# The down weights of the following expert pairs on ScalarE's DMA queue, gate and up on SyncE's

**Trace summary.** How to read it: one execution, slowest core, us unless ns; L and a number is a source line. 1 busy time by engine, 2 the same in 40 slices (tenths; PEclk the granted TensorE clock), 3 DMA queues, 4 the chain that set the end, 5 groups by cost and what they waited for, 6 DMA issues and landing times.

```text
span 1347.2 us, 17648 instructions
## 1 busy us (share of the span) xinstructions
PE 1314.3 (98%) x6157; PEld 637.3 (47%) x6158; DVE 614.4 (46%) x1354; ACT 290.3 (22%) x556; POOL 0.2 (0%) x4
## 2 busy tenths in 40 slices
PE   8999989999999999999999999899999999999996
PEld 7645543444434443444386455434434443444432
DVE  3456654334434444344464666433434344344435
ACT  3333211111111111111242342211111111111112
POOL 0000000000000000000000000000000000000000
PEclk9999999999999999999999999999999999999998
DMA  6733829999999999999747337499999999999994
GB/s 249 296 118 156 320 76 408 408 414 414 414 413 413 414 415 413 413 414 414 295 166 299 126 122 292 154 407 413 413 413 413 415 414 413 414 413 415 413 412 180
DMA packets 95900, 457.46 MB, mean 340 GB/s; under 512 B 6240, under 2 KB 6640, under 8 KB 76272
## 3 DMA queue, kind: packets, MB, share of 16 engines
q1 hardware_dynamic: 95248, 454.76, 84.3%
q10 hardware_dynamic: 608, 2.11, 0.4%
HBM read 455.79 MB, written 1.06 MB: 339 GB/s over the span
## 4 chain that ended last, share of the span: by engine, by line
PE 90%; DMA 4%; DVE 4%; ACT 1%; issue 1%; SPq 0%; DVEq 0%
PE ps L931 31%; PE ps L874 9%; PE ps L966 8%; PE psA L966 8%; PE psA L890 7%; PE ps L758 6%; PE ps L754 4%; PE psA L799 4%; DMA wbuf<-in_exp_w_up 3%; PE psA L820 2%; PE ps L890 2%; PE psA L946 2%; PE ps L714 1%; DMA stage<-in_w_in 1%; PE psA L899 1%
## 5 line engine op out<-in xcount | busy, mean ns | idle before, releaser
L931 PE MATMUL ps<-wbuf,XT 128*64 128x512 f32 x1024 | 230.7, 592 | 1.0 <-DMA wbuf<-in_exp_w_up 1.0
L931 PE MATMUL ps<-wbuf,misc 128*64 128x512 f32 x1024 | 230.7, 592 | 0.0
L1723 DVE SCALAR_TENSOR_TENSOR misc<-misc,ps 128x256 f32<-128x256 f32 x64 | 30.8, 481 | 379.0 <-ACT misc L1215 379.0
L931 PEld LDWEIGHTS ps<-wbuf,XT 128*64 128x64 f32 x1024 | 73.4, 137 | 147.7 <-issue 144.2
L931 PEld LDWEIGHTS ps<-wbuf,misc 128*64 128x64 f32 x1024 | 73.4, 137 | 146.5 <-issue 146.5
L874 PE MATMUL ps<-SelR,X 128*128 128x512 f32 x512 | 129.6, 405 | 1.5 <-DVE misc L1687 0.9
L1265 DVE TENSOR_TENSOR ACC<-ACC,psA 128x512 f32<-128x512 f32 x189 | 123.6, 681 | 1.4 <-DVE shift L1768 0.2
L966 PE MATMUL ps<-wbuf,misc 128*64 128x512 f32 x512 | 124.0, 605 | 0.0
L966 PE MATMUL psA<-wbuf,misc 128*64 128x512 f32 x512 | 120.7, 592 | 0.0
L890 PE MATMUL psA<-Y,SelT 128*128 128x512 f32 x384 | 116.6, 412 | 0.2 <-DVEq L1783 0.2
L1215 ACT ACTIVATE misc<-ps 128x256 f32<-128x256 f32 x64 | 24.6, 385 | 410.2 <-PE ps L931 410.2
(11 more groups left out here) (284 smaller groups left out, 1125.7 us busy)
## 6 DMA issues: line engine op xcount, KB each, us to landing
wbuf<-in_exp_w_gate SPq DMA_DIRECT2D x128, 1024.0 KB, 15.2
wbuf<-in_exp_w_up SPq DMA_DIRECT2D x128, 1024.0 KB, 18.3
wbuf<-in_exp_w_down SPq DMA_DIRECT2D x64, 2048.0 KB, 16.5
stage<-in_w_in SPq DMA_DIRECT2D x12, 2048.0 KB, 8.3
stage<-in_w_out SPq DMA_DIRECT2D x8, 1024.0 KB, 6.7
rowp<-in_rows SPq DMA_DIRECT2D x4, 1024.0 KB, 7.4
stage<-in_w_in SPq DMA_DIRECT2D x2, 1024.0 KB, 5.9
rowp<-decay_rows ACTq DMA_DIRECT2D x4, 512.0 KB, 9.6
```

What stands on the lines that cost most here:

```text
L931: mm = pe.matmul(ps[0][64 * e:64 * e + CAP, :], XG[k][:, CAP * (2 * p + e):CAP * (2 * p + e + 1)], wgu[b][:, e, :, k, :], start=(k == 0), ...
L1723: dve.scalar_tensor_tensor(Hh, HS, gslot, ps[0][:, F:2 * F], ALU.mult, ALU.mult)\
```

**Starting point.**

- time, median of 3: 1349.73 us
- profiled execution, its own time: 1348.95 us
- span of its trace: 1347.2 us
- TensorE matmul busy: 1314.3 us (98%)
- ScalarE busy: 290.3 us (22%)
- VectorE busy: 614.4 us (46%)
- DMA, all queues: 457.46 MB, mean 340 GB/s over the span
- share of the chain that ended last: PE 90%, DMA 4%, DVE 4%
- granted TensorE clock, mean: 0.995

**Computes.**

```python
def body(acc, inp):
    tok, gate, e = inp
    xb = x_pad[tok]
    hb = jax.nn.silu(xb @ w_gate[e]) * (xb @ w_up[e])
    yb = (hb @ w_down[e]) * gate[:, None].astype(xb.dtype)
    return acc.at[tok].add(yb), None
```

**Change tried.** The refills of down leave SyncE's list. ScalarE issues them instead, after its wait for `dn_used` and before its copy, for the pair two further on, except in the last two pairs of the layer. The loads of down for the first two pairs stay on SyncE's queue. Sizes, buffers and semaphores stay as they are.

```diff
@@ -484,10 +484,8 @@
                 with sp.Fori(0, last) as j:
                     for p in range(2, 6):
                         load_gate_up(l, base, 2 * j + p // 2, p % 2)
-                        load_down(2 * j + p // 2, p % 2)
                 for b in range(2):
                     load_gate_up(l, base, 2 * last + 1, b)
-                    load_down(2 * last + 1, b)
                 sp.wait_ge(dn_used[1], base + 2 * last + 3)
                 sp.sem_inc(sp_held, 1)
 
@@ -1229,6 +1227,9 @@
                             act.wait_ge(S.dn_half, g + 1)
                         else:
                             act.wait_ge(dn_used[b], use)
+                            if not (final and p >= 2):
+
+                                act.dma_start(wdn[b], e_down[l][(4 * o + p + 2) % PAIRS]).then_inc(dn_loaded[b], 16)
                         copy(Y2[:, 0, s], ps[3 + n]).then_inc(S.ys_hi, 1)
```

**Forecast.** The prediction took TensorE and the weight transfers to bound the expert part side by side; later gate and up weights at each layer's end add 3.5 us per layer, 7 us in all, to 1349.5 us: 1356.5 us, range 1349 to 1362.

**Outcome.** Run time went up by 0.72%.

The kernel with the change takes 1358.64 us (median of six, 1358.07 to 1360.09) against 1349.56 us of the kernel before, measured beside it (six, 1348.33 to 1350.34): 9.1 us more, ratio 1.0072 with a 95% interval of 1.0061 to 1.0084. It is slower, by 0.7%. The profiled execution of the kernel after took 1359.46 us, that of the kernel before 1348.95 us, so the two traces lie 10.5 us apart.

The account below looks back on a forecast made before the run.

Parts of the forecast that it names:

- The step that the expert part is bound by TensorE and the transfers at once: Expert part, four pairs: TensorE takes 59.73 us without a gap, transfers of 25.17 MB at 413 GB/s take 60.9 us.
- The step that the change touches the order and not the traffic: Expert part's weight loads: no traffic removed; each down load, 2048 KB or 5.1 us of transfers, moves to its own queue.
- The estimate that a down load would be through after about 10 us: Layer end: sharing equally with some 16.6 us of outstanding gate and up traffic, the down load is through after 10 us.
- The size of the delay: Last pair of each layer: gate and up weights land up to 5.1 us later; 3.5 us expected for each layer.
- The step that the delay is absorbed earlier in the layer: Before the layer's end the backlog is smaller, so the later landing of gate and up weights costs nothing.
- The step that ScalarE's own time would not matter: Issuing costs ScalarE about 0.4 us ahead of a copy wanted a matmul group later: no cost.
- The way to no loss: Two queues move up to 2% more, layer-end backlog shrinks by over 5 us, time stays 1349.5 us; within 0.2%: chance 0.25.

**Why the prediction was right, and where its size was off.**

The kernel was forecast at 1356.5 us, 7 us slower, and measured 1358.64 us, 9.1 us slower. The main cause: with the down loads on a queue of their own, they share the transfers with gate and up loads that were issued before them and are needed before them. Those land later by the transfer time of one down load, 2048 KB at 414 GB/s or 5.1 us, and at the end of each of the two layers nothing takes that up. Moving a single down load of each layer, that of the last pair, to ScalarE's queue took the kernel from 1348.63 to 1359.14 us; issuing that load ahead of the second half of gate and up on the one old queue, with nothing on ScalarE, took it to 1361.79 us. With the single load moved, the last half of the up weights landed 10.1 us later than before, twice 5.1 us to within 0.1 us.

- The step that the expert part is bound by TensorE and the transfers at once held. Four pairs, an octet, took TensorE 59.7 us and the transfers 60.8 us. With the change six waits in each layer stand 60.8 us apart: TensorE took over the pace of the transfers.
- The step that the change touches the order and not the traffic held. Both kernels moved 457.46 MB, and from 230 to 655 us the two queues together ran at 413 GB/s, as the one did. The page "DMA: Bandwidth & Descriptors" of the Trainium skill says under "Issuing engines are not separate DMA queues" that transfers started by different engines run on the same 16 DMA engines and interleave. The trace agrees: 2.18 MB of the one queue and 1.94 MB of the other in 10 us, 413 GB/s in all.
- The estimate that a down load would be through after about 10 us, at an equal share of the transfers, was near: 11.8 us in the median of the 60, 13.0 us for the last one. The same page of the Trainium skill says under "Queues, rings and completion order" that each DMA engine goes round between the queues that have work, one packet at a time. The nearly equal megabytes fit with turns between the two queues; equal numbers of packets do not show, as the profile counts 565 on SyncE's queue to 237 on ScalarE's in those 10 us.
- The size of the delay was the term that was off. Its bound, 5.1 us for a layer, was worked out, but 3.5 us was put in the sum, 7 us in all, and no reason was given for the lower figure. The traces have 4.9 and 5.1 us for the two layers, the whole of the bound: the last down load, issued at 1316.54, was complete 13.0 us later, ahead of the last gate and up half at 1333.4, and so had delayed it by all of its bytes. The bound itself was the better estimate, and the 9.1 us between the medians lies nearer to its double than to 7. That 1356.5 us still came within 2.2 us of the measured time is in part luck.
- The step that the delay is absorbed earlier in the layer was true for the first two octets (eight pairs) only. In the third (358 us) TensorE waited 0.38 us, and then once in every octet. These waits do not come on top: the transfers are not idle between them (413 GB/s from 230 to 655 us), so the layer ends when they have drained, and a wait taken early is one less at the end. Six waits in a layer cost 4.9 and 5.1 us, and one load moved at the end of each layer cost as much. They sit at the last pair of each octet, behind three pairs that take TensorE 13.0 us each and the transfers 15.2 us. With only the first three octets of each layer on ScalarE's queue, 24 loads of 60, the kernel took 1348.78 us beside 1348.63: where slack is left, the wrong order is free.
- The step that ScalarE's own time would not matter held. Its second copy starts 0.6 us later where it issues a load (1.67 us of idle time ahead of it, 1.06 us elsewhere), and the 24 loads just told of show that nobody waited for that.
- The way to no loss, a higher rate of two queues, did not occur: 413 GB/s from 230 to 655 us and from 900 to 1322 us, in the kernel before as in the one after.

What the prediction did not have is TensorE's clock, and in the kernel with the change it took no part: its waits are of at most 0.9 us, and the granted clock is 1.00 behind the last of them. With the wrong order on one queue the whole delay fell in one gap of 5 us in each layer, the matmuls after it ran at a lower granted clock and took 4.6 us more in the two layers, and the kernel was 13.2 us slower. Whether waits spread over the layer are cheaper than one gap when that gap falls ahead of the first half (the single load on ScalarE's queue, 10.5 us) is not shown: the 95% intervals, 8.2 to 11.3 us and 8.1 to 12.5 us, overlap.

**What to carry to other kernels.**

When the transfers are saturated, as here at 413 GB/s, one queue that is filled in the order of need is a schedule. In this kernel a second queue took that order away and added no bandwidth. Compare the landing of a load with the moment at which it is needed: a load that lands early is a place where bytes were spent too soon, and where the transfers have no time to spare another load pays for them. Price such a change at the full transfer time of the load that overtakes (5.1 us here), once for each stretch at whose end the compute engine waits for the transfers (here each layer), and not for each load: 60 loads cost 9.1 us, two cost 10.5 us, and 24 early ones 0.15 us, which is within the noise.

**What was not expected of the hardware.**

TensorE ran its matmuls more slowly behind a long gap. After 3.7 to 3.8 us of waiting the granted clock averaged 0.67 over the next 5.15 us; after 4.9 to 5.0 us it averaged 0.59 and 0.64 over the next 6.13 and 5.71 us. Of the two levels, 2.4 and 1.2 GHz, that is a mixture in which the lower one (0.50) holds for most of the stretch; after it the windows show 1.00 again. Sixteen matmuls took 5.35 to 6.14 us in place of 3.60. What that costs depends on what comes next. With the wrong order on one queue the slow matmuls were the last that waited for weights, and they added 4.6 us to the waits. With a single load of each layer on ScalarE's queue they were those of the first half, the second half had to wait for its weights in any case, and they cost 0.3 us at most in a layer. Behind the last wait of the kernel after, 0.6 us, the clock was 1.00.

SyncE's issue of one load took 0.37 us at times and several at others: 5.51 us for the up load at 1269.22 in the kernel before, 2.32 us for the one at 1302.20. Taking the down loads off that queue did not end this (3.52 us for an up load at 1211.81 in the kernel after). What sets the length was not tested; since the transfers were busy all along it cost nothing that the traces show.
